# Fused score maxima with biases scaled ahead on ScalarE, and three reorderings, in a three-layer attention and mixer kernel (Trainium2, one core)

## The chip, the cores and the metric

One core of one Trainium2 chip. The metric is the device time of one execution in microseconds; before the change the median of three runs is 896.04 us (895.83 to 897.33). The engines are named as in the profile: PE (TensorE), DVE (VectorE), ACT (ScalarE), POOL (GpSimd) and SP, which queues the weight loads.

## What is computed

256 tokens of width 1024 pass through three layers, all in float32. The reference, cut to what matters here:

```python
def _rmsnorm(x, g):                       # per head for queries and keys
    return x * rsqrt(mean(x * x) + EPS) * g
...
# layer 1: convolution branch (a) and causal attention (b), 8 heads of 64
# layer 2: attention c with three branches, and windowed attention d with sinks
s_c   = q @ kc.T * d**-0.5 - slope * dist_c      # branch 0: 15 compressed keys
sc    = q @ ks.T * d**-0.5 - slope * dist        # branch 1: selected blocks
s_win = q @ kw.T * d**-0.5 - slope * dist        # branch 2: window
o = gate0 * o_cmp + gate1 * o_slc + gate2 * o_win
# attention d: window of 128, a learned sink joins the maximum and the sum
# each part is gated: y = o * silu(z)
# layer 3: retention, dilated attention, gates, and a squared-relu MLP
```

Every score thus is (query . key) times the query's own root-mean-square factor, plus a bias that depends on head and distance only (-1e30 where masked). The softmax needs the maximum of each row of that sum.

## The kernel before

**Products.** Activations lie transposed (channels on partitions). A float32 product is three matmuls in a faster format, high weight by high part, low weight by high part, high weight by low part. Weights come in units of 1 MB; ACT rounds a unit to its high part (`passing`, line 1402, which is called with the next group's name and does the units that are due by then), POOL subtracts to get the low part (`low`). For the units in PLACED POOL makes both parts. A product of 256 columns is two chunks of 24 matmuls (`chunk`), named `zb1.0`, `zb1.1` and so on.

**Narrow attention** (parts b, c, d) works in units of four heads by 128 queries. Part b has four units, part c twelve (two head groups, two query tiles, and branches 1, 2, 0 in each), part d four: in the list of `narrow_attention(PART["c"] + PART["d"], FILL_CD)` c units are 0 to 11 and d units 12 to 15. Keys are 128 in the first query tile and 256 in the second, 15 for branch 0. For each unit:

- PE `scores` (line 936; matmuls of L951 and L964) into two banks that every unit uses, so the next unit's scores wait until DVE has read these (`sc_free`).
- DVE `score_max` (line 1923): four passes L1946 (scores x query factor + bias), then one maximum over all of it (L1955, or L1958 with a few small steps for the sink), `mx_ready`.
- ACT `exps` (line 1485): four exponentials with sums (L1494). DVE `normalise` (line 1969, L1993) scales them, `p_ready`.
- PE `transposes` (L978), ACT copies them out (`transposed_out`, L1512), PE `mix` (L1009), DVE `mixed_out` (L2010).

The order of the units on each engine is written out by three functions named `narrow_attention`: PE, line 1087; ACT, line 1581; DVE, line 2099. On DVE step i is: normalise unit i, the gates named in the step's fill (`E:` items), mixed_out of unit i - 2, score_max of unit i + 2. On ACT: the tanh of those gates, exponentials of unit i + 1, the copies of unit i, late items (`L:`), weights. On PE: scores of i + 2, transposes of i, mix of i - 1, and the step's filling from the lists FILL_B and FILL_CD (gate projections zb, za, zc, zd, modulation ad, mod, and halves H: of the output product). In the first step PE does the transposes first and the scores of unit 2 behind them.

**Head norms.** For q and k groups ACT squares the projection (`head_squares`, line 1439), PE sums the squares (`head_sums`, line 903, L917; L921 for the compressed keys "cmp"), DVE makes a variance (`variance`, line 1838), ACT the root (`root`, line 1451), DVE the reciprocal (`head_norm_end`, line 1903). They use one bank in turn, so PE's sums of one group wait for the variance of the group before, and `variance` also waits until the group before is wholly done. Order: ..., qc0, qc1, qd0, cmp, qd1, kd. In the head of layer 2 PE does, behind the product kd: sums of qd1, the compressed values vc2, the scores of c unit 0 (line 1280), zc0's first half, the sums of kd, the scores of unit 1 (line 1283), zc0's second half. ACT's `head_squares("kd", ...)` first splits the weights due before kd (here zc1), and the table for the exponentials is loaded after kd's root (L1467 is a table load and a dummy).

**Layer 3's part a** (dilated attention, wide heads) already uses a fused pass in `score_max`, L1934: scores plus bias with an immediate scale of 1, and the row maximum as a by-product. In the trace it is CUSTOM_DVE_ANT_0 with DVE_READ_ACCUMULATOR2_ANT behind it; L1939 takes the maximum of three of them.

## Time and profile before

| | |
|---|---|
| median of 3 runs | 896.04 us (895.83 to 897.33) |
| the profiled execution | 893.14 us, its span 891.4 us |
| PE, busy and matmuls | 865.0 us, x6944 |
| PE weight loads | 819.1 us |
| DVE | 418.7 us, x967 |
| ACT | 456.8 us, x674 |
| POOL | 673.7 us, x552 |
| mean granted clock of PE | 0.997 of full speed |

The span cut in 40 slices of 22.3 us, each digit the busy tenths of the engine in that slice (9 is 90% or more), PEclk the granted clock in tenths:

```profile
PE   7999999998989999999999999999999999999997
PEld 6898899997878999889997799999999999999997
DVE  3899645635885666945464123131134652210001
ACT  3535667356565733353444556776335765544431
POOL 0987449758734799898768677768889899997880
PEclk9999999999999999999999999999999999999998
DMA  8855586884120398775765444445536555545421
```

The first layer's narrow attention lies at 76 to 125 us, the head of the second layer at 155 to 211, its narrow attention at 211 to 281, part a at 498 to 620. The busy time of PE counts matmuls from start to modelled end. "Idle before" in a row of a timeline is the time in which the engine did nothing ahead of that instruction, with what released it.

### The profile page before, as it was taken

The page shows a single profiled execution, that of the slowest core. Times are in us where ns is not written, and L with a number is a line of the kernel's source. Part 1 is how long each engine was busy: PE and PEld are TensorE (multiplying, and loading weights), DVE is VectorE, ACT ScalarE, POOL GpSimd, SP SyncE. Part 2 cuts the span into 40 slices and gives each one's busy share as a digit, 9 for nine tenths or more (in the row PEclk, how much of TensorE's full clock was granted, in tenths as well). Part 3 has the DMA queues.
Part 4 walks back from the last instruction along what each step waited for, and adds up shares of the span by engine and source line. Part 5 has one row for each costly group of instructions (what it writes and reads, how often), then busy time and mean ns, then how long its engine had stood idle before and what let it go on. Part 6 is the DMA issues. An engine that isn't in the chain of part 4 may idle for free.

```text
span 891.4 us, 16939 instructions
## 1 busy us (share of the span) xinstructions
PE 865.0 (97%) x6944; PEld 819.1 (92%) x6944; DVE 418.7 (47%) x967; ACT 456.8 (51%) x674; POOL 673.7 (76%) x552
## 2 busy tenths in 40 slices
PE   7999999998989999999999999999999999999997
PEld 6898899997878999889997799999999999999997
DVE  3899645635885666945464123131134652210001
ACT  3535667356565733353444556776335765544431
POOL 0987449758734799898768677768889899997880
PEclk9999999999999999999999999999999999999998
DMA  8855586884120398775765444445536555545421
GB/s 313 346 182 196 202 283 230 289 326 143 49 96 2 101 412 311 308 302 208 262 235 192 146 175 152 147 164 185 189 132 258 206 189 190 189 143 189 190 95 48
DMA packets 28484, 177.62 MB, mean 199 GB/s; under 512 B 3144, under 2 KB 5844, under 8 KB 8056
## 3 DMA queue, kind: packets, MB, share of 16 engines
q1 hardware_dynamic: 27112, 174.87, 53.8%
q10 hardware_dynamic: 1296, 1.68, 0.7%
q8 instruction: 55, 0.90, 0.4%
q14 instruction: 21, 0.17, 0.1%
HBM read 174.95 MB, written 3.43 MB: 200 GB/s over the span
## 4 chain that ended last, share of the span: by engine, by line
PE 92%; DVE 4%; ACT 2%; issue 1%; POOL 1%; DMA 1%; POOLq 0%; SPq 0%; DVEq 0%; ACTq 0%
PE proj L781 20%; PE proj L783 19%; PE proj L784 19%; PE proj L817 3%; PE proj L863 3%; PE proj L860 3%; PE proj L862 3%; PE mixed L1009 1%; PE proj L1130 1%; PE mixed L992 1%; PE scores L951 1%; PE transposed L978 1%; PE proj L841 1%; PE proj L843 1%; PE proj L844 1%
## 5 line engine op out<-in xcount | busy, mean ns | idle before, releaser
L683 POOL TENSOR_TENSOR w_lo<-raw,w_hi 128x512 fp32r<-128x512 f32 x348 | 445.2, 1322 | 123.6 <-ACT w_hi L1421 123.4
L783 PE MATMUL proj<-parts,w_lo 128*128 128x256 f32 x1016 | 284.4, 280 | 0.6 <-POOL w_lo L683 0.6
L781 PE MATMUL proj<-parts,w_hi 128*128 128x256 f32 x968 | 275.4, 285 | 0.5 <-POOL w_lo L683 0.3
L784 PE MATMUL proj<-parts,w_hi 128*128 128x256 f32 x968 | 270.4, 279 | 0.0
L1421 ACT ACTIVATE w_hi<-raw 128x2048 fp32r<-128x2048 f32 x84 | 160.9, 1915 | 108.5 <-DMA raw<-in_weights 59.0
L783 PEld LDWEIGHTS proj<-parts,w_lo 128*128 128x128 f32 x1016 | 191.1, 188 | 1.7 <-POOL w_lo L683 0.8
L781 PEld LDWEIGHTS proj<-parts,w_hi 128*128 128x128 f32 x968 | 181.9, 188 | 3.5 <-issue 2.1
L784 PEld LDWEIGHTS proj<-parts,w_hi 128*128 128x128 f32 x968 | 182.5, 189 | 0.0
L683 POOL TENSOR_TENSOR w_lo<-arena,w_hi 128x512 fp32r<-128x512 f32 (+2 forms) x56 | 67.7, 1258 | 29.0 <-ACT w_hi L1421 29.0
L1433 ACT ACTIVATE arena<-proj 128x512 f32<-128x512 f32 x32 | 18.9, 596 | 53.0 <-PE proj L784 36.3
L781 PE MATMUL proj<-hid_hi,w_hi 128*128 128x256 f32 x160 | 45.1, 282 | 0.0
L784 PE MATMUL proj<-hid_lo,w_hi 128*128 128x256 f32 x160 | 45.1, 282 | 0.0
L860 PE MATMUL proj<-w_hi,parts 128*128 128x512 f32 x112 | 45.0, 402 | 0.0
L783 PE MATMUL proj<-hid_hi,w_lo 128*128 128x256 f32 x160 | 44.9, 280 | 0.0
L863 PE MATMUL proj<-w_hi,parts 128*128 128x512 f32 x112 | 44.3, 396 | 0.0
L862 PE MATMUL proj<-w_lo,parts 128*128 128x512 f32 x112 | 44.3, 395 | 0.0
L2467 DVE SCALAR_TENSOR_TENSOR xT<-proj,mod,xT 128x256 f32<-128x256 f32 x8 | 3.9, 484 | 79.7 <-PE proj L784 79.7
L683 POOL TENSOR_TENSOR w_lo<-raw,w_hi_a 128x512 fp32r<-128x512 f32 x28 | 37.2, 1366 | 4.0 <-ACT w_hi_a L1421 3.9
L683 POOL TENSOR_TENSOR w_lo<-raw,w_hi_b 128x512 fp32r<-128x512 f32 x20 | 26.3, 1348 | 10.6 <-ACT w_hi_b L1421 10.5
L2487 DVE SCALAR_TENSOR_TENSOR scores<-proj,tmp 128x512 f32<-128x512 f32 x14 | 9.8, 699 | 44.1 <-ACT tmp L1805 44.1
L783 PEld LDWEIGHTS proj<-hid_hi,w_lo 128*128 128x128 f32 x160 | 30.3, 189 | 0.0
L784 PEld LDWEIGHTS proj<-hid_lo,w_hi 128*128 128x128 f32 x160 | 30.0, 188 | 0.0
(438 smaller groups left out, 2125.7 us busy)
## 6 DMA issues: line engine op xcount, KB each, us to landing
raw<-in_weights SPq DMA_DIRECT2D x106, 1024.0 KB, 5.0
arena<-in_weights SPq DMA_DIRECT2D x31, 1024.0 KB, 7.3
wide<-in_weights SPq DMA_DIRECT2D x9, 1024.0 KB, 6.9
probT<-in_weights SPq DMA_DIRECT2D x8, 1024.0 KB, 6.0
dil_lines<-dil_line SPq DMA_DIRECT2D x1, 2304.0 KB, 12.8
prob<-in_weights SPq DMA_DIRECT2D x2, 1024.0 KB, 5.6
dil_bias<-dil_lines SPq DMA_DIRECT2D x1, 1536.0 KB, 10.8
xT<-in_x SPq DMA_DIRECT2D x4, 256.0 KB, 5.9
```

The source lines that it names most:

```text
L683: nc.gpsimd.tensor_tensor(lo_slots[RAW_AT[n]][:, at], raw_slots[RAW_AT[n]][:, at], hi_slots[HI_AT[m]][:, at].bitcast(F32), ALU.subtract).t ...
L781: nc.tensor.matmul(dst, whi, h, start=first, stop=False)
L783: nc.tensor.matmul(dst, wlo, h, start=False, stop=False)
L784: last = nc.tensor.matmul(dst, whi, lo[:, k, :], start=False, stop=stop)
L817: last = nc.tensor.matmul(pair["banks"][i][:, S * j:S * j + S], w[low][:, k, P * j:P * j + P], parts[:, part, k, :], start=fresh, stop=fin ...
L841: nc.tensor.matmul(dst, parts[:, 0, k, at], whi[:, k, 0:n], start=first, stop=False)
L860: nc.tensor.matmul(banks[t], parts[:, 0, kk, at], whi[:, k, :], start=kk == 0, stop=False)
L862: nc.tensor.matmul(banks[t], parts[:, 0, kk, at], wlo[:, k, :], start=False, stop=False)
L863: last = nc.tensor.matmul(banks[t], parts[:, 1, kk, at], whi[:, k, :], start=False, stop=kk == KD - 1)
L1421: nc.scalar.activation(hi_slots[HI_AT[m]][:, 0:kt * w], raw_slots[RAW_AT[n]][:, 0:kt * w], ACT.Copy) \
L1433: nc.scalar.activation(dst, b[:], fn, scale=scale).then_inc(free_of(name), 1)
L2487: V.scalar_tensor_tensor(square, bank(name)[:], 0.0, r, ALU.max, ALU.mult).then_inc(free_of(name), 1)
```

## The change

It scales the biases of parts c and d on ACT by the root (the reciprocal of the query's factor), so that one fused pass on DVE, (scores + scaled bias) x factor with the row maximum, does what the pass and the wide maximum did. For that the root is kept in a tensor of its own, q_rms. The first query tile's scaled biases go to free columns of dil_bias (first_bias), the second's overwrite the table. Branch 0 of c keeps the old pass. The scaling copies of c stand on ACT in the head of layer 2, those of d inside the narrow attention at steps 2, 6, 7 and 12. Beside that PE's sums of kd stand ahead of the first scores, DVE's variance of cmp ahead of qd0's reciprocal, zc1's split on ACT behind the table load, and in layer 1 the scores of the third b unit behind the first half of zb1.

```diff
-FILL_B = [x.split() for x in ("zb1 ad0 L:mean E:zb0", ...
+FILL_B = [x.split() for x in ("zb1.0 S: zb1.1 ad0 L:mean E:zb0", ...
-    "N:kd E:zc0", "zc1.0 E:kd", ...
+    "S: N:kd E:zc0", "zc1.0 E:kd", ...
+SCALE_BEFORE, SCALE_BEHIND = {6: (0, 1), 12: (1, 1)}, {2: (0, 0), 7: (1, 0)}
...
+        q_rms = sb("q_rms", [P, 2, 2, 8])
+        first_bias = dil_bias[:].rearrange("p g h j -> p (g h j)")[:, 2048:3072].rearrange("p (a h j) -> p a h j", a=2, h=4)
...
+        def bias_of(part, at, qt, i):
+            f, b = divmod(i, 2)
+            return first_bias[:, at, i] if qt == 0 else dict(c=alibi, d=swa)[part][:, 2 * at + b + 4 * f, :]
...
@@ PE narrow_attention @@
-                    if not i:
-                        scores(units[2])
                     if i and UNITS[u - 1][3]:
                         mix(u - 1)
                     for name in fill[i]:
-                        between(name)
+                        if name == "S:":
+                            scores(units[2])
+                        else:
+                            between(name)
@@ PE, head of layer 2 @@
+            head_sums("kd")
             scores(PART["c"][0])
             chunk("zc0", "0")
-            head_sums("kd")
             scores(PART["c"][1])
@@ ACT @@
-                b = ready(name)
+                b = ready(name, name != "kd")
...
-                    nc.scalar.activation(rstd_of(name), rstd_of(name), ACT.Sqrt).then_inc(norm_sqrt, 1)
+                    nc.scalar.activation(root_of(name), rstd_of(name), ACT.Sqrt).then_inc(norm_sqrt, 1)
...
+            def scale_bias(part, at, qt):
+                act.wait_ge(norm_sqrt, NORM_AT[f"q{part}{at}"] + 1)
+                if qt:
+                    act.wait_ge(sem(f"{part}_bias"), 2 * at + 1)
+                elif part == "d":
+                    act.wait_ge(const_in, 16 * 2)
+                    act.wait_ge(sc_free, [u for u in PART["c"] if UNITS[u][4:6] == (at, 0) and UNITS[u][2]][-1] + 1)
+                for i in range(4):
+                    f, b = divmod(i, 2)
+                    i8 = 4 * qt + 2 * b + f
+                    last = nc.scalar.activation(bias_of(part, at, qt, i), bias_of(part, at, 1, i)[:, S - P * (qt + 1):S], ACT.Copy,
+                                                scale=q_rms[:, "cd".index(part), at, i8:i8 + 1])
+                last.then_inc(sem(f"{part}_bias"), 1)
...
+                    if u - PART["c"][0] in SCALE_BEFORE:
+                        scale_bias("d", *SCALE_BEFORE[u - PART["c"][0]])
                     transposed_out(u, range(key_tiles(u)))
+                    if u - PART["c"][0] in SCALE_BEHIND:
+                        scale_bias("d", *SCALE_BEHIND[u - PART["c"][0]])
...
             hidden_copy(0, "hidk")
+            for qt in range(2):
+                scale_bias("c", 0, qt)
             head_squares("qd0", fl(qdT[:, 0:2]))
...
             hidden_silu(1, "hTv", "c_v_b1")
+            for qt in range(2):
+                scale_bias("c", 1, qt)
             head_squares("qd1", fl(qdT[:, 2:4]))
...
             table(ACT.Exp)
+            passing("kd")
             narrow_attention(PART["c"] + PART["d"], FILL_CD)
@@ DVE @@
-                    dve.wait_ge(norm_done, n)
+                    dve.wait_ge(norm_done, NORM_AT["qc1"] + 1 if name == "cmp" else n)
...
+                if part == "d" or part == "c" and br:
+                    dve.wait_ge(sem(f"{part}_bias"), 2 * at + qt + 1)
+                    for i in range(4):
+                        f, bi = divmod(i, 2)
+                        i8 = 4 * qt + 2 * bi + f
+                        ins = V.tensor_tensor_reduce(out=e[:, i, 0:n], in0=sc[f][:, S * bi:S * bi + n], in1=bias_of(part, at, qt, i),
+                                                     scale=q_rstd[:, "bcd".index(part), at, i8:i8 + 1], scalar=-3e38,
+                                                     op0=ALU.add, op1=ALU.max, accum_out=s[:, 8 + i:9 + i])
+                    ins.then_inc(sc_free, 1)
+                    dve.wait_ge(sc_free, u + 1)
+                    if part == "c":
+                        V.tensor_reduce(s[:, 4:8], s[:, 8:12].unsqueeze(2), AX.X, ALU.max, negate=True).then_inc(mx_ready, 1)
+                        return
...
@@ DVE, head of layer 2: order of the calls @@
-qc0, first_half, qc1, first_half, variance qd0, end qd0, variance cmp, end cmp, vc2, variance qd1, end qd1, score_max 0, variance kd, end kd
+qc0, first_half, qc1, first_half, variance qd0, variance cmp, end qd0, end cmp, variance qd1, end qd1, variance kd, vc2, score_max 0, end kd
```

In d's units the small steps for the sink read the maximum of the four row maxima instead of a wide maximum (L1958).

## Rows read from the trace of the kernel before

**Rows 1.** Busy time by window: from:to, length, then engines' busy us, granted clock, DMA.
```profile
199.00:203.00 4.00, 3.64 (x31) 3.43 (x30) 0.20 (x1) 2.87 (x5) 2.65 (x3) 1.00 0.66 209
...
203.00:281.00 78.00, 67.91 (x665) 59.56 (x666) 60.44 (x180) 46.58 (x169) 50.76 (x54) 1.00 0.21 72
...
320.00:330.00 10.00, 10.00 (x88) 10.00 (x87) 8.18 (x9) 2.92 (x2) 10.00 (x9) 1.00 1.02 420
```

**Rows 2.** Timeline of PE, odd-even layer: start, length, instruction, [idle before, releaser].
```profile
203.42 1.02 PE L917 MATMUL sums<-small,sq 128*128 128x2 f32 x8 [0.78 <-DVE rstd L1851]
...
205.93 0.39 PE L1062 MATMUL proj<-parts,w_hi 128*128 128x256 f32 x1 [0.29 <-ACT arena L1449]
...
214.46 0.63 PE L978 MATMUL transposed<-cols,prob 128*128 128x128 f32 x4 [1.45 <-DVE prob L1993]
...
227.13 0.66 PE L978 MATMUL proj<-cols,prob 128*128 128x128 f32 x4 [0.74 <-DVE prob L1993]
...
237.32 0.66 PE L978 MATMUL transposed<-cols,prob 128*128 128x128 f32 x4 [0.95 <-DVE prob L1993]
...
250.65 0.66 PE L978 MATMUL proj<-cols,prob 128*128 128x128 f32 x4 [0.89 <-DVE prob L1993]
...
262.36 0.66 PE L978 MATMUL transposed<-cols,prob 128*128 128x128 f32 x4 [2.18 <-DVE prob L1993]
...
268.27 0.66 PE L1009 MATMUL mixed<-probT,arena 128*64 128x128 f32 x8 [0.76 <-DVE arena L2010]
```

**Rows 3.** Timeline of PE: the wait in the first layer, and a half product's end.
```profile
86.25 0.72 PE L964 MATMUL scores<-arena 64*128 64x128 f32 x8 [1.26 <-DVE prob L1946]
...
208.87 0.50 PE L917 MATMUL sums<-small,sq 128*128 128x2 f32 x4
```

**Rows 4.** Timeline of DVE: two scores units, 128 and 256 keys wide.
```profile
206.21 1.13 DVE L1946 SCALAR_TENSOR_TENSOR prob<-scores,q_rstd,arena 128x128 f32<-128x128 f32 x4
...
207.44 0.69 DVE L1955 TENSOR_REDUCE stat<-prob 128x4 f32<-128x512 f32 x1
...
222.54 1.66 DVE L1946 SCALAR_TENSOR_TENSOR wide<-scores,q_rstd,arena 128x256 f32<-128x256 f32 x4 [0.62 <-PE scores L964]
...
224.30 1.22 DVE L1955 TENSOR_REDUCE stat<-wide 128x4 f32<-128x1024 f32 x1
```

**Rows 5.** Timeline of DVE, part a: fused pass, first of three, and the small maximum.
```profile
498.79 0.29 DVE L1934 CUSTOM_DVE_ANT_0 wide<-scores,dil_bias 128x128 f32<-128x128 f32 x1 [0.79 <-PE scores L951]
...
499.54 0.16 DVE L1939 TENSOR_REDUCE stat<-stat 128x1 f32<-128x3 f32 x1
...
505.47 0.42 DVE L1934 CUSTOM_DVE_ANT_0 prob<-scores,dil_bias 128x256 f32<-128x256 f32 x1 [5.77 <-PE scores L951]
...
506.63 0.16 DVE L1939 TENSOR_REDUCE stat<-stat 128x1 f32<-128x3 f32 x1
```

**Rows 6.** Timeline of ACT: scaled copies of 256 columns, and a weight's high part.
```profile
286.44 0.84 ACT L1669 ACTIVATE x_gain_two<-proj,gain 128x256 fp32r<-128x256 f32 x2
...
203.44 1.89 ACT L1421 ACTIVATE w_hi<-raw 128x2048 fp32r<-128x2048 f32 x1
```

**Rows 7.** Timeline of ACT: the idle places that take the scaling.
```profile
189.70 0.60 ACT L1444 ACTIVATE sq<-proj 128x512 f32<-128x512 f32 x1 [2.64 <-PE proj L784]
...
199.81 0.60 ACT L1444 ACTIVATE sq<-proj 128x512 f32<-128x512 f32 x1 [3.71 <-PE sums L921]
...
225.87 0.60 ACT L1522 ACTIVATE arena<-proj 128x512 f32<-128x512 f32 x1 [2.12 <-PE proj L1065]
...
240.42 0.60 ACT L1512 ACTIVATE probT<-transposed 128x512 f32<-128x512 f32 x1 [2.49 <-PE mixed L1009]
...
265.46 0.60 ACT L1512 ACTIVATE probT<-transposed 128x512 f32<-128x512 f32 x1 [2.17 <-PE mixed L1009]
```

**Rows 8.** Timelines of ACT and DVE: the fifth unit's exponentials end, its normalising begins.
```profile
228.24 0.19 ACT L1494 ACTIVATION_READ_ACCUMULATOR wide<-wide,stat 128x1 f32 x1
...
228.68 0.17 DVE L1984 RECIPROCAL sums<-stat 128x4 f32<-128x4 f32 x1
```

More of the change, by code:

```diff
@@ L58 @@
 XW, XSTEP = S + 2, S + 16
-FILL_B = [x.split() for x in ("zb1 ad0 L:mean E:zb0", "za0 L:sq E:zb1 E:ad0 L:centre", "za1 E:za0 L:var", "ad1 B:wo0 L:scale")]
+FILL_B = [x.split() for x in ("zb1.0 S: zb1.1 ad0 L:mean E:zb0", "za0 L:sq E:zb1 E:ad0 L:centre", "za1 E:za0 L:var", "ad1 B:wo0 L:scale")]
 FILL_CD = [x.split() for x in (
-    "N:kd E:zc0", "zc1.0 E:kd", "zc1.1", "E:zc1", "modA zd0.0.0", "zd0.0.1 E:modA", "",
+    "S: N:kd E:zc0", "zc1.0 E:kd", "zc1.1", "E:zc1", "modA zd0.0.0", "zd0.0.1 E:modA", "",
     "zd0.1", "zd1.0 E:zd0", "", "zd1.1.0", "zd1.1.1", "L:y0", "H:0 E:zd1 L:y1", "H:1", "")]
+SCALE_BEFORE, SCALE_BEHIND = {6: (0, 1), 12: (1, 1)}, {2: (0, 0), 7: (1, 0)}
 PLACED = ("zd0", "zd1", *(f"wo1_{i}" for i in range(4)))
@@ L1907, in head_norm_end @@
                         dve.wait_ge(*evacuated(src))
-                    V.reciprocal(rstd_of(name), rstd_of(name)).then_inc(norm_done, 1)
+                    V.reciprocal(rstd_of(name), root_of(name)).then_inc(norm_done, 1)
                     return
@@ L1940, in score_max @@
                     return
-                for i in range(4):
+                if part == "d" or part == "c" and br:
[11 more added lines that the diff above has]
+                        return
+                for i in range(4) if part == "b" or part == "c" and br == 0 else ():
                     f, bi = divmod(i, 2)
                     h = 2 * (2 * at + bi) + f if part == "b" else 2 * at + bi + 4 * f
-                    bias = cmp_bias[:, qt, h, :] if part == "c" and br == 0 else (swa if part == "d" else alibi)[:, h, S - n:S]
+                    bias = cmp_bias[:, qt, h, :] if part == "c" else alibi[:, h, S - n:S]
                     i8 = 4 * qt + 2 * bi + f
@@ L1953, in score_max @@
                 dve.wait_ge(sc_free, u + 1)
-                if part == "b" or part == "c" and br:
+                if part == "b":
                     V.tensor_reduce(s[:, 4:8], e[:, :, 0:n], AX.X, ALU.max, negate=True).then_inc(mx_ready, 1)
@@ L1957, in score_max @@
                 top = st[:, S + 12 + 4 * (u % 3):S + 12 + 4 * (u % 3) + 4]
-                own.did(V.tensor_reduce(top, e[:, :, 0:n], AX.X, ALU.max, negate=True))
+                own.did(V.tensor_reduce(top, e[:, :, 0:n] if part == "c" else s[:, 8:12].unsqueeze(2), AX.X, ALU.max, negate=True))
                 own.settle()
@@ L2349, in _ @@
             first_half(1)
-            for name in ("qc0", "qc1", "qd0"):
+            for name in ("qc0", "qc1"):
                 variance(name)
                 head_norm_end(name, name, None, None)
-                if name[1] == "c":
-                    first_half(2 + int(name[2]))
+                first_half(2 + int(name[2]))
+            variance("qd0")
             variance("cmp")
+            head_norm_end("qd0", "qd0", None, None)
             head_norm_end("cmp", "kc2", kcn, "c_knorm_cmp_g")
+            variance("qd1")
+            head_norm_end("qd1", "qd1", None, None)
+            variance("kd")
             b = ready("vc2")
             V.tensor_tensor(vcn[0:NCMP, :], b[0:NCMP, 0:P], vb2, ALU.add).then_inc(free_of("vc2"), 1)
-            variance("qd1")
-            head_norm_end("qd1", "qd1", None, None)
             dve.wait_ge(*evacuated("vdgt"))
@@ L2363, in _ @@
             score_max(PART["c"][0])
-            variance("kd")
             head_norm_end("kd", "kd", None, None)
```

2 lines of the change are left out of this document (added).

## The prediction

> **What bounds the kernel now.** I read the page first. TensorE (PE) is busy 865.0 of 891.4 us and the granted clock stays at full speed but for the last slice, so a change can only pay where PE's queue stands still. Of the forty slices the 10th and the 12th read 8 for PE instead of 9, where DVE is high: the second layer's narrow attention. The list of who waits for whom, cut to 199 to 281 us, names DVE as the one that ends nearly every wait of PE. Busy time by window gives the size: 82 us hold 3.64 + 67.91 = 71.55 us of PE, so 10.45 us stand empty [rows 1]. In the same 78 us DVE is busy 60.44, ACT 46.58 and POOL 50.76: none is full, it is a ring in which the scores of one unit, their maximum on DVE, the exponentials on ACT, the normalising on DVE and the transposes on PE follow each other, with halves of the gate projections as PE's filling. PE's timeline shows the eight largest holes [rows 2]: 0.78 and 0.29 in front of the first scores, 1.45 at the first transposes, then 0.74, 0.95, 0.89, 2.18 and 0.76. They add up to 8.04; some 2.4 us lie in holes of 0.6 and less. In the first layer's attention one hole stands, 1.26 us, at the third unit's scores, released by DVE's pass over the second's [rows 3]. All other slices but the first and the last read 9, so what is gained should be kept.
>
> **First layer.** Half of zb1's product is put ahead of the third scores. A half product is 24 matmuls: zc0's first half starts at 205.93 [rows 2] and the next instruction behind it starts at 208.87 [rows 3], 2.94 us. That covers 1.26, so the hole closes. Price: these scores end some 1.6 us later than now. On DVE a gate of 0.7 us stands before their use anyway, and DVE then waits for PE's later work, so the lateness dies there. Its weight must be split by then: the projection now starts right behind these scores and waits for nothing. Gain 1.26, I take 1.25.
>
> **Head of the second layer.** The compressed keys' variance no longer waits for qd0's reciprocal, which hangs behind ACT's square-root table. It can run when its sums are there, long before, and the wait of 0.78 for it [rows 2] goes. The sums of kd stand ahead of the first scores instead of behind zc0's first half: 0.35 us of PE moved, but kd's root, its table load for the exponentials and thus the first exponentials come about 3 us sooner. For this ACT no longer splits zc1 (1.89 us [rows 6]) before kd's square. The split is not gone: it now stands behind the table load and right in front of the first exponentials. My placing, each step as long as its kind is now: kd's product ends at 203.42 - 0.78 = 202.64; sums of qd1 to 203.65; kd's square and copy on ACT to 204.3, beside vc2; sums of kd to 204.5; variance and root 0.5, to 205.05; table and its dummy 1.5, to 206.6; the split to 208.5; four exponentials of 1.65 to 210.1. PE meanwhile: first scores to 205.2, zc0's half to 208.1, second scores to 208.8; DVE's second maximum ends at 210.2, zc0's other half at 211.6. The first maximum is ready near 206.7, so the split delays the exponentials by 1.8 us, but DVE can't normalise before 210.2. It is hidden with 0.1 us to spare. POOL gets zc1 at 208.5 instead of 205.4 and has it at 213.5; PE wants it at 215.7. The first transposes come at 211.6 instead of 214.46. The wait for kd's copy (0.29) goes because the square and copy now run during vc2 and these sums. Gain 0.78 + 0.29 + 1.45 = 2.5 us.
>
> **Scores units.** Twelve units (eight of part c, four of d) change. Now: four passes and a maximum over all, 207.44 + 0.69 - 206.21 = 1.92 us at 128 keys and 224.30 + 1.22 - 222.54 = 2.98 at 256 [rows 4]. After: four fused passes that give their own maximum, and a maximum of four numbers. The trace has the fused pass only in part a, with an immediate scale: three and the gap behind take 499.54 - 498.79 = 0.75 and 506.63 - 505.47 = 1.16 [rows 5], so four would take 0.96 and 1.51, and the small maximum 0.16. That is the low bound: 1.12 and 1.67. Here the scale is a column of SBUF, as in today's passes, whose four take 1.13 and 1.66 [rows 4]. With as much a pass and 0.11 for the gap and read-out the unit is 1.40 and 1.93, which I take, as these passes have the same operands; it saves 0.5 and 1.05. The far bound adds the read-out of 0.08 in full to each and no overlap: 1.9 and 2.5. DVE saves 6 x 1.55 = 9.3 us in all. What PE gets of it:
> The wait of 0.74 at 227.13: the exponentials in front of it end at 228.43 and DVE begins at 228.68 [rows 8] for the unit whose transposes come next, so DVE was late by 0.25 only; the rest hangs on zc1's end, tanh and exponentials. For 0.74 and the 0.2 behind it I take 0.25.
> The wait of 0.95: DVE runs without a stop from 222.5 to there and three cheaper units (1.05 + 0.5 + 0.5) lie in it. I take 0.85.
> 0.89: two wide units in front, 2.1 saved. All of it goes, 0.9.
> 2.18: between unit 13's scores and these transposes lie one wide unit and a normalising on DVE. It falls by 1.05.
> 0.76: 1.5 saved in front, the tanh of zd1 also ends sooner, 0.6.
> Sum 3.65. Of the 2.4 us of small holes 0.6 at the very end (the last but one output) stays; I take 0.85.
>
> **Scaling on ACT.** 32 copies. A pair of 256 columns with a scale column takes 0.84, one alone 0.48, so each further one 0.36 [rows 6]: four are 1.5 us; four of 128 lie between nothing and 1.5, I take 1.1. The two groups for part c (2.6 each) fall where ACT idles 2.64 and 3.71; those for d (1.1 or 1.5 each) where it idles 2.12, 2.49, about 2.2 and 2.17 [rows 7]. Cost nothing. If the cover is gone, the dearest is the last, ahead of the tanh of zd1 and the 0.76 wait: at most 1.5 us.
> These copies read SBUF, the pair in the row reads PSUM. The Trainium skill (VectorE: DVE Perf Modes, the section on the TRN2 errata) charges an ACT instruction 52 cycles more from SBUF than from PSUM; an estimate by it is some 0.04 us for each of 32, so 0.17 on the last group, and the sum would be 0.1 us smaller. No row here shows it.
>
> **Sum.** 1.25 + 2.5 + 3.65 + 0.85 = 8.25 us. The profiled execution took 893.14 (span 891.4), which becomes 884.9; it ran 2.9 below the median of the runs shown, 896.04. Taken from that median: 887.8.
>
> **Rivals.**
> Dear fused pass: at the far bound a wide unit saves 0.5 and a narrow one nothing, 3 us on DVE. The head and first layer keep their 3.75, the ring gives about 1.7: 890.6. For: a column scale on this pass appears nowhere in the trace. 0.17.
> Cheap fused pass and shorter rests: the low bound saves 0.28 more a unit, the 2.18 wait falls by another 0.28 and the small holes close: 10.5 in all, 885.5. 0.06.
> Given back later: at 320 to 330 us DMA is at 1.02 and POOL at 10.0 [rows 1]. PE eight microseconds sooner could meet weights that aren't split; then most goes and the time is 894.5 to 896. Against: PE has no hole there, and each of these loads waits in SP's queue for PE's own progress, so they move along. 0.07.
> Slower: the fused pass with a column scale falls into a slow form. Place: twelve units on DVE, in the ring. It decides from a pass of 0.41 us (128) and 0.68 (256), against 0.24 and 0.38 now seen with an immediate; to eat the other gains too it must reach 0.45 and 0.75. At 0.6 and 1.05 DVE gains 13 us of work, less 3.75: 905. 0.05.
> Nothing but the reorderings: the units' gain is swallowed by ACT (tanh, exponentials, copies in one queue): 892. 0.06.
> By matmul records PE's holes are 10.45 us. The Trainium skill (Trainium Kernel Development and Optimization, Best Practices) says that matmul busy time misleads, since matmuls are pipelined, and to go by LDWEIGHTS. In this stretch those are busy 3.43 + 59.56 us of 82 [rows 1], so 19 us are open, and the ring, once no longer held by DVE, could give up to 8.5 us more than my bound: 880. Against: rows back to back have both engines taken, and the fixed order of PE's queue sets what can move. 0.02.
>
> **How the numbers follow.** Forecast 0.57. A measurement of this kernel can tell 0.2%, 1.8 us, from no change. Faster: the forecast, the dear and the cheap pass, the reorderings alone, the pipelining case and some of the given-back one: 0.89. Same 0.06. Slower 0.05. Range 885.0 to 892.5: it holds the forecast, both bounds of the fused pass and the case of 892, 0.85 together less their edges.
>
> **What would show it.** First exponentials about 3 us sooner, right behind a high part of 1.9; no wait of the qd1 sums; first transposes near 211.6 less the first layer's 1.25; fused passes about 0.28 and 0.42 apart; largest hole left about 1.1 us, at the transposes of unit 12; PE's idle from 199 to the end of attention near 3.5 instead of 10.45. It is wrong if a fused pass takes over 0.6 us, if ACT's scaling stands between a maximum and its exponentials, or if PE waits for POOL after 290 us.

## The result, and the profile after

The changed kernel takes 884.66 us (median of 4 runs, 884.18 to 885.23), the kernel before 896.25 in the same comparison (4 runs, 895.83 to 897.33): a ratio of 0.9868, 95% interval 0.9853 to 0.9883, 11.6 us less. Forecast was 887.8 within 885.0 to 892.5; the result lies 0.34 us below the lower end. The profiled execution took 884.18 (span 882.4). The sum of holes, set against the profiled execution of the kernel before (893.14), gave 884.9. In what follows, a "fall" is a stretch in which TensorE's granted clock is at the lower of its two levels, 1.2 instead of 2.4 GHz, and the mean granted clock is that of a whole execution, as a share of full speed.

The page of the changed kernel: the span, the busy line, PE's slices, the granted clock by slice, and the shares of the chain.

```profile
span 882.4 us, 17028 instructions
...
PE 863.6 (98%) x6944; PEld 817.8 (93%) x6944; DVE 408.9 (46%) x1015; ACT 468.2 (53%) x706; POOL 674.2 (76%) x552
...
PE   7999999999989999999999999999999999999997
...
PEclk9999999999999999999999999999999999999998
...
PE 95%; DVE 2%; ACT 1%; issue 1%; POOL 1%; DMA 1%; POOLq 0%; SPq 0%; DVEq 0%; ACTq 0%
```

Before, the 10th and the 12th slice of PE read 8; now only the 12th does. Busy time by window, the counterpart of [rows 1]:

```profile
199.00:203.00 4.00, 4.00 (x42) 3.81 (x41) 1.44 (x7) 2.78 (x9) 3.75 (x4) 1.00 0.89 317
203.00:281.00 78.00, 73.60 (x715) 65.81 (x714) 53.81 (x229) 57.21 (x192) 50.80 (x55) 1.00 0.19 65
320.00:330.00 10.00, 10.00 (x88) 10.00 (x87) 6.70 (x7) 3.84 (x2) 10.00 (x8) 1.00 1.00 410
```

In the first two windows PE is busy 77.60 us instead of 71.55; in the second DVE is busy 53.81 instead of 60.44 and ACT 57.21 instead of 46.58 (the window stays where it was, so it now holds some 8 us more of what comes behind the attention). At 320 to 330 us PE still has no hole, with POOL at 10.00 and DMA at 1.00: nothing is given back there.

PE's timeline, the rows with a wait of 0.3 and more from the first transposes to the end of attention (cf. [rows 2]), and in front of them the first transposes:

```profile
209.73 0.60 PE L990 MATMUL transposed<-cols,prob 128*128 128x128 f32 x4
...
211.96 1.13 PE L976 MATMUL scores<-arena 64*128 64x256 f32 x8 [0.49 <-DVE prob L1996]
213.41 0.66 PE L990 MATMUL proj<-cols,wide 128*128 128x128 f32 x4 [0.32 <-DVE wide L2043]
225.63 0.66 PE L990 MATMUL proj<-cols,wide 128*128 128x128 f32 x4 [0.66 <-DVE wide L2043]
...
254.69 0.66 PE L990 MATMUL transposed<-cols,prob 128*128 128x128 f32 x4 [1.18 <-DVE prob L2043]
...
260.60 0.66 PE L1021 MATMUL mixed<-probT,arena 128*64 128x128 f32 x8 [0.83 <-DVE arena L2060]
...
270.90 1.10 PE L1021 MATMUL mixed<-probT,arena 128*64 128x128 f32 x16 [0.63 <-DVE scores L2060]
```

The waits of 1.26, 0.78, 0.29 and 1.45 are gone, 2.18 has become 1.18, and the three of 0.7 to 0.95 in between have become one of 0.66; the one of 0.76 is 0.83 now. Another wait, in front of unit 14's transposes, is gone too:

```profile
272.76 0.66 PE L978 MATMUL proj<-cols,prob 128*128 128x128 f32 x4 [0.80 <-DVE prob L1993]
```

This is a row of the kernel before; the prediction counted it among the holes of 0.6 and less. The last row of the changed kernel is the mix that stood at 279.57 before: 8.67 us sooner.

The timeline of DVE, one unit of 128 keys and one of 256 (in each the first pass, its read-out and the small maximum; cf. [rows 4]):

```profile
203.46 0.35 DVE L1983 CUSTOM_DVE_ANT_0 prob<-scores,dil_bias,q_rstd 128x128 f32<-128x128 f32 x1 [0.51 <-PE scores L976]
203.74 0.08 DVE L1983 DVE_READ_ACCUMULATOR2_ANT stat<- 128x1 f32 x1
...
204.67 0.16 DVE L1989 TENSOR_REDUCE stat<-stat 128x4 f32<-128x4 f32 x1
...
213.67 0.47 DVE L1983 CUSTOM_DVE_ANT_0 prob<-scores,arena,q_rstd 128x256 f32<-128x256 f32 x1
214.07 0.08 DVE L1983 DVE_READ_ACCUMULATOR2_ANT stat<- 128x1 f32 x1
...
215.40 0.16 DVE L1989 TENSOR_REDUCE stat<-stat 128x4 f32<-128x4 f32 x1
```

From start to start a pass takes 0.27 and 0.40 (the next stand at 203.74 and 214.07), the unit 1.37 and 1.89, where 1.40 and 1.93 were taken. ACT, at the head (table load, split, first exponential), and one group of four scaling copies:

```profile
203.03 1.28 ACT L1480 ACT_TABLE_LOAD   x1
204.32 0.20 ACT L1480 ACTIVATE stat<-cols 128x1 f32<-128x1 f32 x1
204.56 1.92 ACT L1434 ACTIVATE w_hi<-raw 128x2048 fp32r<-128x2048 f32 x1
206.38 0.39 ACT L1507 ACTIVATE prob<-prob,stat 128x128 f32<-128x128 f32 x1
...
219.01 1.27 ACT L1524 ACTIVATE dil_bias<-arena,q_rms 128x128 f32<-128x128 f32 x4
```

The first exponential starts at 206.38 instead of 211.37. Of these 4.99 us, 1.88 were there by the end of the first layer (the wait for POOL's low part at 136.30 stands at 134.42), so the head gave 3.1, right behind the split, as forecast.

The granted clock of the changed kernel is full up to 875 us. From 875.8 on, where the last two groups of matmuls begin, it is at the lower level. The kernel before also ends at the lower level, but from 886.3 on, where its last matmuls are all but done. From the last wait for ACT to the end of the span the changed kernel takes 7.80 us (874.60 to 882.4), the kernel before 7.33.

```profile
0.00:875.00 875.00, 861.35 (x6936) 815.88 (x6936) 406.85 (x1011) 467.19 (x703) 672.94 (x551) 1.00 0.55 202
876.00:882.00 6.00, 1.85 (x8) 1.55 (x8) 1.88 (x3) 0.39 (x1) 1.27 (x1) 0.50 0.47 175
```

So a mean clock of 0.996 or 0.997 need not hold any fall before the end; a fall that loses 1.7 us of 890 takes another 0.002 off it.

### The profile page after: what moved, and what is told of

It is laid out like the page before. It is cut to its first block, busy times and chain, and to the rows that moved or that the text cites. A ratio compares the mean times of both kernels' runs of the same rounds, so it can differ in the third digit from the quotient of the medians.

```text
span 882.4 us, 17028 instructions
## 1 busy us (share of the span) xinstructions
PE 863.6 (98%) x6944; PEld 817.8 (93%) x6944; DVE 408.9 (46%) x1015; ACT 468.2 (53%) x706; POOL 674.2 (76%) x552
## 4 chain that ended last, share of the span: by engine, by line
PE 95%; DVE 2%; ACT 1%; issue 1%; POOL 1%; DMA 1%; POOLq 0%; SPq 0%; DVEq 0%; ACTq 0%
PE proj L793 20%; PE proj L795 19%; PE proj L796 19%; PE proj L829 4%; PE proj L874 3%; PE proj L872 3%; PE proj L875 3%; PE mixed L1021 1%; PE scores L976 1%; PE transposed L990 1%; PE proj L1074 1%; PE proj L1143 1%; PE mixed L1004 1%; PE scores L963 1%; PE proj L1077 1%; PE proj L1076 1%
## 5 line engine op out<-in xcount | busy, mean ns | idle before, releaser
L795 PE MATMUL proj<-parts,w_lo 128*128 128x256 f32 x1000 | 279.4, 279 | 0.6 <-POOL w_lo L695 0.6
L793 PE MATMUL proj<-parts,w_hi 128*128 128x256 f32 x952 | 270.3, 284 | 0.6 <-POOL w_lo L695 0.4
L796 PE MATMUL proj<-parts,w_hi 128*128 128x256 f32 x952 | 265.8, 279 | 0.0
L795 PEld LDWEIGHTS proj<-parts,w_lo 128*128 128x128 f32 x1000 | 188.1, 188 | 1.7 <-POOL w_lo L695 0.8
L793 PEld LDWEIGHTS proj<-parts,w_hi 128*128 128x128 f32 x952 | 179.0, 188 | 3.4 <-issue 2.2
L796 PEld LDWEIGHTS proj<-parts,w_hi 128*128 128x128 f32 x952 | 179.0, 188 | 0.0
L793 PEld LDWEIGHTS proj<-hid_hi,w_hi 128*128 128x128 f32 x160 | 30.2, 188 | 0.0
```

What stands on the lines that cost most here:

```text
L793: nc.tensor.matmul(dst, whi, h, start=first, stop=False)
L795: nc.tensor.matmul(dst, wlo, h, start=False, stop=False)
L796: last = nc.tensor.matmul(dst, whi, lo[:, k, :], start=False, stop=stop)
```

## The experiments

Three stretches of PE's timeline serve as rulers below: from the wait for POOL at 134 to 137 us to the first transposes of part c (the head), from there to the last mix's wait (the ring), and from the third layer's last wait for ACT's copy to the wait for ACT at the very end (the tail). Each starts and ends at PE's own instructions, so it leaves out when the first weights arrive, which differs by some tenths from run to run (the first wait is 5.6 to 6.5 us). What comes between that first wait and the head scatters more, by 1.5 us among profiles of the same code there. In the kernel before they are 78.16, 65.11 and 265.03; in the changed one 75.31, 61.17 and 264.09.

**The kernel before, again (no edit).**

> The kernel before, unchanged, run again with a profile. The question: its runs shown take 895.8 to 897.3 us, its profiled execution 893.14. Theory A (single executions of it scatter by some 3 us, and the profiled one was a quick one): this profiled execution takes 895 to 897, and its trace shows where the 3 us lie, as more idle time of PE around the holes of 199 to 281 us or as transfers that land later. Theory B (the profiled execution is quicker as such): 893 again and the timed ones 896. Ratio to the kernel before 1.000 in either.

Measured: 895.85 median of 12 runs (893.84 to 897.78), ratio 0.9991 (0.9978 to 1.0003). The profiled execution took 894.07 and has the waits of the first trace to 0.1 us. Single executions scatter, and they scatter with the mean granted clock: the five at 0.997 took 893.84 to 894.12, the six at 0.995 and 0.996 took 895.82 to 896.16, the one at 0.992 took 897.78. So Theory A holds in that the profiled execution of [rows 1] was a quick one, although by its own time this one fits Theory B's 893 better than Theory A's 895 to 897. An execution like the five at 0.997 is called undisturbed below. Where the 3 us lie this trace doesn't show, since it is of a quick one too: its clock is full up to the last product, as in the first.

**The three parts alone.** The first layer:

```
- FILL_B: "zb1 ad0 ..."          scores(units[2]) behind the first transposes
+ FILL_B: "zb1.0 S: zb1.1 ad0 ..."   (FILL_CD starts with "S:")
```

> The kernel before with only the first layer's part of the change: zb1's half in front of the third scores. By my prediction 1.25 us faster than before (ratio 0.9986), all of it at the hole of 1.26. Rival: 1.9 us faster (0.9979), because the end of the first layer's projection on DVE came 1.9 us sooner in the changed kernel; then the later weight split or the smaller waits behind give the other 0.65. Null: 0, if the gain is taken back at the next gate.

Measured: 896.24 (12 runs, 893.5 to 897.16), ratio 0.9999 (0.9988 to 1.0010): nothing, though the hole is gone from the trace, and the head begins 0.9 us sooner (135.53 instead of 136.44 in e0). Its mean clock is 0.992 to 0.995 in all twelve. The trace shows where that went: two falls of the granted clock to the lower level, 1.2 GHz. PE's timeline with two of its waits, and the window behind each:

```profile
202.69 1.02 PE L917 MATMUL sums<-small,sq 128*128 128x2 f32 x8 [0.77 <-DVE rstd L1852]
...
262.91 1.12 PE L978 MATMUL transposed<-cols,prob 128*128 128x128 f32 x4 [2.19 <-DVE prob L1994]
```

```profile
203.00:209.00 6.00, 5.78 (x44) 5.39 (x44) 2.79 (x10) 2.24 (x4) 4.32 (x4) 0.72 0.51 180
262.00:267.00 5.00, 4.09 (x40) 3.76 (x42) 4.60 (x14) 1.84 (x9) 0.00 (x0) 0.66 0.44 180
```

The last column but two is the granted clock: 0.72 over 6 us and 0.66 over 5 are 1.7 us of PE's time lost in each. PE was busy without a stop from 192 to 201.9, then stood in the wait of 0.77, and the clock fell at 204.7, 2 us behind its end; the other fall begins at 262.7, in the last tenths of the wait of 2.19. In the two profiles of the kernel before the clock stays at 2.4 GHz through the same holes.

The head:

```
+ head_sums("kd")            in front of scores(PART["c"][0]), not behind zc0's half
+ ready(name, name != "kd")  and passing("kd") behind the table load
+ compressed variance waits for qc1's end; variance("cmp") in front of qd0's end
```

> The kernel before with only the reorderings at the head of the second layer (kd's sums first, compressed variance sooner, the split of zc1 behind kd's table load, the DVE order that belongs to it); scores units as before. By my prediction 2.5 us faster than before (ratio 0.9972). Rival, the dear DVE ring: DVE's second maximum, 1.92 instead of 1.40 us a unit, now ends last, and the transposes come 1.0 us later than in the changed kernel: 1.5 us faster (0.9983). Other rival: 3.5 us or more, if these parts carry what the sum of 8.25 missed.

Measured: 892.47 (10 runs, 891.41 to 894.15), ratio 0.9962 (0.9951 to 0.9974), 3.4 to 3.6 us by the medians, the number of the second rival. But its two quickest executions (891.41 and 891.59, at 0.998) lie 2.3 to 2.7 below the undisturbed ones of e0, near the 2.5 forecast; the rest is the clock that the median of the kernel before has lost. In the trace the head is 75.87 instead of 78.08 in e0, so 2.2 us, with 0.22 of the first transposes' wait left: the second maximum still takes the unfused unit's 1.92 us [rows 4]. The ring is 1.3 longer, with one fall of the clock at 262 to 265.

The fused units and the scaling, with the old order of the first layer and head:

```
- scalar_tensor_tensor x4; tensor_reduce over all
+ tensor_tensor_reduce x4 with accum_out; tensor_reduce over 4; scale_bias on ACT
```

> The kernel before with only the fused scores units and ScalarE's scaling of the biases; order of the first layer and of the head as before. By my prediction 3.65 + 0.85 = 4.5 us faster than before (ratio 0.9950). Rival, parts overlap: the ring gains more when it starts later, 5.5 to 6.5 us. Rival, the 2.9 us by which usual executions of the kernel before lie above its profiled one sit in this ring: 7 us (0.992).

Measured: 888.95 (6 runs, 887.93 to 892.15), ratio 0.9932 (0.9911 to 0.9952), 7.1 us. The ring is 60.97 instead of 65.08: 4.1 us by holes, against 4.5 forecast. So the second rival's number came, but not for its reason: the other 3 us lie neither in the ring nor in the head (78.06). One of them turned up in the tail, below; against undisturbed executions the quickest of this kernel gains 5.2 to 5.9 (887.93 against 893.14 and 893.84), so the other two are mostly clock that the median of the kernel before has lost.

**Idle work in the holes.** 48 products in front of seven waits:

```
+ for _ in range(extra): matmul(t[:, 0:P], ident, ident)   before the wait for p_ready
```

> The kernel before with idle work for PE in its holes: in seven places right in front of the waits of 0.74 to 2.18 us that PE stands in, 48 products of the identity with itself that write a PSUM region which PE writes anew right behind; no result changes and no hole is gained, since the products run while PE would wait. Theory A (the 3 us by which the usual execution lies above the profiled one are falls of the granted clock behind these holes, 1.7 us for each): executions above 895 disappear, all lie near 893 to 894.5, the mean clock is 0.997 or more in all: median 893.7, ratio 0.9973. Theory B (the falls have nothing to do with the holes, or are not what makes the scatter): median 896 and the same scatter, 893 to 898. Cost of the filling itself, if the products outlast the wait: up to 0.3 us a place, 1 us in all.

Measured: 900.23 (6 runs), ratio 1.0041 (1.0027 to 1.0055). A product took 0.24 us, so 9 and 15 of them, 2.2 and 3.6 us, outlasted waits of 1.45 and 2.18, and three of the places were off by a unit. Neither theory's time came; the mean clock was 0.998 in four of six, 0.996 in two. With the right lengths and places:

> The kernel before with PE's holes filled again, this time by the length that a product showed in the first attempt (0.24 us each, which made that filling up to 1.4 us too long a place): 3 products in front of qd1's sums, 5 in front of the first transposes, 2, 3, 3, 7 and 2 in front of units 3, 6, 9, 12 and 13. They end before the wait does, so no time is lost or gained by them. Theory A (falls of the clock behind holes make the scatter): nearly all executions at 893 to 894.5 with a mean clock of 0.997 or more, median 893.8 (ratio 0.9970). Theory B (falls come whatever PE does in the holes): median 896 to 896.8 like the kernel before, and its scatter.

Measured: 894.35 (11 runs, 893.86 to 894.87), ratio 0.9980 (0.9971 to 0.9988). The mean clock is 0.997 or 0.998 in all eleven; of the kernel before, beside it, in 2 of 15. PE's timeline, the filling (L980) and the wait that is left at unit 12, and the window of the ring:

```profile
260.22 1.83 PE L980 MATMUL transposed<-cols 128*128 128x128 f32 x14
262.48 0.66 PE L987 MATMUL transposed<-cols,prob 128*128 128x128 f32 x4 [0.43 <-DVE prob L2002]
```

```profile
203.00:281.00 78.00, 74.12 (x714) 65.09 (x713) 60.55 (x181) 46.56 (x170) 50.72 (x54) 1.00 0.21 74
```

The transposes of unit 12 still come when DVE lets them (262.48; 262.40 in e0). No work is done sooner, and yet the median falls by 1.6 us and the scatter from over 3 us to 1: the falls of the clock behind the holes made the scatter (Theory A, though the median is 0.5 above its 893.8). This is about half of the 3.1 us that the sum missed. The 1 us of scatter that is left doesn't follow the mean clock: the executions at 0.998 took 894.54 to 894.87, those at 0.997 893.86 to 894.35.

**One part undone in the changed kernel.** The first layer's:

> The changed kernel with the first layer's part undone. By the sum of holes 1.25 us slower than the changed kernel: 885.9. Alone on the kernel before this part gave nothing (896.24 against 896.09), its executions having lost clock more often. Theory A: without the large holes of the ring there is nothing for the clock to fall behind but the 1.26 hole, so 885.9 to 886.5 with a mean clock of 0.996 to 0.997. Theory B (the part is worth nothing anywhere): 884.7.

Measured: 886.06 (4 runs, 885.42 to 886.68), ratio to before 0.9881 (0.9867 to 0.9896): 1.4 us slower than the changed kernel's 884.66, clock 0.998 in all. The times were measured in different comparisons, and the intervals of the ratios overlap; the slowest of the changed kernel's eight executions in two comparisons took 885.36, the quickest of these 885.42. Theory A, with a higher clock than it had. The traces say the same: from the end of the first wait to the wait for POOL 130.6 us pass on average in the eight profiles that have the hole (129.96 to 131.38) and 129.4 in the ten that don't (128.50 to 130.00), 1.2 less.

The head's:

> The changed kernel with the reorderings at the head of the second layer undone. By the sum of holes 2.5 us slower than the changed kernel: 887.2. Theory A: the holes at the head (0.8, 0.3, 1.4) stay and some executions lose clock there, 1.7 us each time: lowest 887, median 888 to 889, scatter of 2 us or more. Theory B: no more clock lost than in the changed kernel, 887.2 within 0.5.

Measured: 888.06 (4 runs, 887.92 to 888.64), ratio 0.9905 (0.9891 to 0.9919): 3.4 slower. The clock was 0.995 to 0.998, but the scatter of 2 us that Theory A wanted didn't come: two executions at 0.998 took 887.92 and 888.10, two with clock lost 888.02 and 888.64. The trace has a fall at 204 to 208 us and the head at 79.54, 1.5 above e3's. Between the theories: no large scatter, but all of it 0.7 us or more above the 887.2.

The fused units (the kernel before with both reorderings, so the buffer `q_rms` is missing too, which is worth 1.0 us by e12 below):

> Both reorderings, the first layer's and the head's, without the fused scores units. By the sum of holes 4.5 us slower than the changed kernel: 889.2; by the two parts alone (0 and 3.6 below 896.09) 892.5. Theory A: the hole of 2.2 us stays and clock is lost behind it in most executions: lowest 889.5 to 890, median 891 to 892. Theory B: 889.2 with a scatter below 1 us.

Measured: 892.56 (6 runs, 890.5 to 893.76), ratio 0.9950 (0.9935 to 0.9965): 7.9 slower than the changed kernel, of it 1.0 the buffer. The two at 0.997 took 890.50 and 890.74, the other four 892.1 to 893.76. The trace has a fall at 259 to 263 us, which begins 0.2 behind the 2.19 wait. Theory B is out; Theory A had the falls right, and both its figures 0.5 us too low.

**Is the scaling covered?** Before each of part d's four scalings:

```
+ for i in range(4): activation(spare[:, 8 * at + 4 * qt + i], ident[:, 0:9], Copy, scale=...)
```

> The changed kernel with four more copies of 9 columns on ScalarE in front of each of the four scalings of part d, into a spare place: some 0.2 us each, 0.8 a group, 3.2 in all; no result changes. By my prediction the scaling is covered by ScalarE's idle places and only the last group, ahead of zd1's end, may show: the same time as the changed kernel, 884.7, or up to 0.8 more. Rival (the ring has become bound by ScalarE): 1.6 to 3.2 us more, 886.3 to 887.9.

Measured: 885.13 (4 runs, 884.08 to 885.3), ratio 0.9876 (0.9862 to 0.9890). A group of the added copies takes 0.86 us in the trace, so 3.4 in all; from the wait for POOL to the last mix 136.70 us pass instead of 136.48. (This ruler decides, since the tail is 0.36 us quicker with the added buffer, below.) So the scaling is covered, with 0.8 us of room or nearly so in each of the four places.

**The place of the split.** `ready("kd")` and no `passing("kd")`, all else as changed:

> The changed kernel with the split of zc1 put back in front of kd's square on ScalarE (kd's sums and the compressed variance stay ahead). By my placing the square then runs 1.9 us later, PE waits for it in front of kd's sums, and the first exponentials come as late as before: 1.0 to 1.9 us slower than the changed kernel, 885.7 to 886.6. Rival: the first scores are held up behind kd's sums by the full split and more than before, so that all of the head's gain and more is gone: 888 or above. Other rival: the split is hidden in either place, 884.7.

Measured: 887.23 (4 runs, 885.82 to 887.84), ratio 0.9901 (0.9883 to 0.9919), 2.6 slower. PE's timeline shows the wait for kd's square:

```profile
203.28 0.61 PE L929 MATMUL sums<-small,sq 128*128 128x2 f32 x4 [1.03 <-ACT sq L1457]
```

The clock falls behind it at 204 to 208 us, the head is 77.97 instead of 75.31. The wait itself is the 1.0 of the lower bound, the rest the fall: the one execution at a mean clock of 0.997 took 885.82, 1.2 above the changed kernel, the other three 886.64 to 887.84.

**A new order.** One half of zd1's product behind unit 13's scores:

```
- FILL_CD: "zd1.1.0", "zd1.1.1", "L:y0"
+ FILL_CD: "", "zd1.1.0 zd1.1.1", "L:y0"
```

> The changed kernel with one half of zd1's product moved behind the scores of unit 13 and the transposes of unit 11, so that DVE, which stood 1.05 us for these scores, gets them some 1.4 us sooner and the wait of 1.18 in front of unit 12's transposes goes. Of it 0.5 comes back in front of unit 11's transposes, which DVE's normalising then ends. Theory: 0.5 to 0.7 us faster than the changed kernel, 884.0. Rival: the exponentials of unit 12 end at 251.45 whatever PE does and hold its normalising, and the half moved makes zd1's end late: 884.7 to 885.5.

Measured: 884.32 (4 runs, 883.36 to 884.69), ratio 0.9868 (0.9854 to 0.9882): not told apart from the changed kernel. So it ran again, beside the changed kernel:

> The changed kernel with one half of zd1's product behind unit 13's scores, once more, beside the changed kernel in the same comparison. In the first run 884.32 against 884.66 of another day's chip. Theory: 0.3 to 0.7 us faster than the changed kernel beside it. Rival: equal within 0.2.

> The changed kernel once more. 884.2 to 885.3, mean clock 0.996 or more in all; if it has falls of the clock too, some executions at 886 to 887.

Measured: 883.91 (4 runs, 883.69 to 884.04; ratio to before 0.9857, 0.9842 to 0.9872) and 885.11 for the changed kernel (4 runs, 884.57 to 885.36; 0.9870, 0.9855 to 0.9885). The executions don't overlap, the intervals of the ratios do. The trace explains 0.7 of the 1.2: from the wait for POOL to the last mix 135.75 us instead of 136.42. PE's timeline in the new order:

```profile
249.38 1.14 PE L976 MATMUL scores<-arena 64*128 64x256 f32 x8
250.80 0.61 PE L990 MATMUL proj<-cols,prob 128*15 128x128 f32 x4 [0.29 <-DVE prob L2043]
...
254.79 0.66 PE L990 MATMUL transposed<-cols,prob 128*128 128x128 f32 x4
```

The wait of 1.18 is gone and 0.29 came back one unit earlier. The other half of the difference lies ahead of the head, where the edit changes nothing (135.25 against 135.93), so only the 0.7 can be put down to the order. The changed kernel had no execution below a mean clock of 0.996 in either comparison.

**The tail.** The seven first profiles without the new buffer `q_rms` show 265.03 us (one 265.02) in the tail, the six with it 264.08 or 264.09; e9, which reserves 576 bytes more, shows 263.73. The timeline has no wait of PE in between. The edit:

```
+ q_rms = sb("q_rms", [P, 2, 2, 8])      behind q_rstd, never used
```

> The kernel before with the change's new buffer of 128 bytes a partition reserved and not used: every buffer behind it lies 128 bytes further on, nothing else differs. Question: in the last 265 us before the end, which the change doesn't touch and where PE never waits, all seven profiles without the new buffer show 265.03 us from the first part-a wait to the last and all with it 264.09. Theory A (where the buffers lie sets it): 264.09 there, some 0.95 us faster than before, ratio 0.9990. Theory B (it is the instructions that the change adds or something they trigger): 265.03 there, ratio 1.000.

Measured: 894.76 (12 runs, 892.16 to 896.37), ratio 0.9977 (0.9965 to 0.9989). PE's timelines, the two ends around the 107 us ahead of the tail and the tail itself, of the kernel before, the changed one, and this one:

```profile
511.76 0.91 PE L951 MATMUL scores<-arena 128*128 128x128 f32 x6 [0.73 <-issue]
...
884.07 0.61 PE L891 MATMUL sums<-cols,wide 128*128 128x2 f32 x4 [0.68 <-ACT wide L1473]
```

```profile
503.30 0.91 PE L963 MATMUL scores<-arena 128*128 128x128 f32 x6 [0.73 <-issue]
...
874.60 0.61 PE L903 MATMUL sums<-cols,wide 128*128 128x2 f32 x4 [0.69 <-ACT wide L1486]
```

```profile
516.02 0.91 PE L952 MATMUL scores<-arena 128*128 128x128 f32 x6 [0.73 <-issue]
...
887.32 0.61 PE L892 MATMUL sums<-cols,wide 128*128 128x2 f32 x4 [0.69 <-ACT wide L1474]
```

372.31, 371.30 and 371.30 us. Theory A: where the buffers lie, and nothing else, is worth 1.0 us here. Why a matmul's time depends on it stays open. The executions also show the clock's steps well: two at 0.997 and 0.998 took 892.2, four at 0.995 took 893.4 to 894.1, six at 0.993 took 895.5 to 896.4. The profiled one of them, at 0.993, has two falls in its trace (206.7 and 264.7). Read so, one fall costs 1.4 us and two 3.6. The median falls by 1.8 beside the kernel before; the rulers show 1.0 of it, and the 0.8 that is left is not explained.

**The first layer with filled holes.**

> The kernel before with the holes of the second layer's ring filled and the first layer's part of the change. Alone this part gave nothing (896.24 against 896.09, with clock lost in every execution); filled holes alone gave 894.35. Theory A (the 1.26 us are gained, and two falls of the clock behind the second layer's holes took them back): 893.0 to 893.2, with a mean clock of 0.997. Theory B (the part is worth nothing before the fused passes): 894.3.

Measured: 892.85 (5 runs, 892.6 to 893.88), ratio 0.9959 (0.9945 to 0.9973), clock 0.998 in four and 0.996 in one: 1.5 us below e8 (in another comparison; by the ratios 0.0021, 1.9 us). Theory A: the part is worth its hole once the clock isn't lost behind the later ones.

## Why the prediction was wrong

The mechanisms and the direction were right, and the sum came near against its own execution: 884.9 forecast, 884.18 profiled, 884.66 median. The step that failed is the last one of the sum, "Taken from that median: 887.8". It took the 2.9 us by which the usual execution of the kernel before lies above its profiled one for something that the change leaves alone. Most of them, 1.6 us by e8 and some 2 by the undisturbed executions of e0, are falls of the granted clock behind PE's holes (e1, e8, e12, e13), and the change closes most of the holes. A second term was put at nothing without a word: the new buffer moves what lies behind it, and that alone is worth 1.0 us (e12). Together they make up the 3.1 us by which the result lies below 887.8. With the holes filled by idle work alone the kernel before drops from 895.93 to 894.35 (e8), and its undisturbed executions take 893.8 to 894.1 (e0).

That 884.9 came near its own execution is in part luck. Between the two profiled executions 9.0 us of span lie: 1.88 up to the head, 2.85 in the head, 3.94 in the ring, 0.07 in the 107 us ahead of the tail and 0.94 in the tail, less 0.2 between ring and part a and less 0.5 at the very end, where the clock fell sooner. The sum had none of four of these: the buffer's 1.0 and a start that was 0.5 quicker in this execution, and against them the 0.2 and the 0.5. They leave 0.8.

The sum of holes by its terms, from the rulers:

- First layer, 1.25 taken: 1.4 (886.06 less 884.66, e5), 1.5 (894.35 less 892.85, e13), and 1.2 by the mean of the traces. Alone it was worth nothing (e1), which no row of [rows 3] could tell.
- Head, 2.5 taken: 78.16 less 75.31 is 2.85. The placing in the prediction had it (214.46 to 211.6 is 2.86), the sum only added the three waits. The first transposes were to come at 211.6 less 1.25, 210.35; they came at 209.73, and the 0.6 between is the first layer's: its end came 1.88 sooner (1.4 by the hole, the rest by a quicker start of this execution). Alone the head gives 2.2 (e2): the last of it needs the shorter second maximum. The placing of the split behind the table load was worth 2.6 us (e10), 1.0 as a wait and the rest as clock, which no row of [rows 2] told.
- Ring, 3.65 and 0.85 taken: 65.11 less 61.17 is 3.94. The fused pass was sized right (1.37 and 1.89 a unit, 1.40 and 1.93 taken); what PE got of it was 0.6 less. The 0.74 and the 0.2 behind it became 0.66 (0.25 taken), the 0.95 and 0.89 went (0.85 and 0.9 taken), the 2.18 fell by 1.0 (1.05 taken). What failed here is the term for the 0.76 wait, of which 0.6 was to go: it is 0.83. The prediction let it hang on DVE's passes in front. DVE's timeline, the kernel before and the changed one, shows that DVE itself stood idle in front of it, for ACT's tanh of zd1, so a cheaper pass could give nothing:

```profile
267.10 0.69 DVE L2021 SCALAR_TENSOR_TENSOR arena<-arena,proj 128x512 f32<-128x512 f32 x1 [0.73 <-ACT arena L1522]
```

```profile
259.43 0.69 DVE L2071 SCALAR_TENSOR_TENSOR arena<-arena,proj 128x512 f32<-128x512 f32 x1 [1.19 <-ACT arena L1550]
```

Of the small holes 0.85 was to go. Those of 0.26 and 0.31 are 0.49 and 0.32; what went is the one of 0.80 at 272.76, which the prediction's list of the eight largest passed over (it has one of 0.29 instead, and the 0.63 at the end is over 0.6 too). That this term came out near, at about 0.6, is luck. PE's idle time from 199 to the end of attention is 4.4 us (68.60 busy of the 73 to 272), 3.5 was forecast.
- Scaling, nothing taken: nothing found (e9). The groups take 1.27 (128 columns) and 1.70 (256) where 1.1, a choice, and 1.5 were taken; by [rows 6] four of 256 come to 0.84 + 2 x 0.36 = 1.56. The Trainium skill (VectorE: DVE Perf Modes, the section on the TRN2 errata) gave an estimate of 0.04 us more for each copy that reads SBUF instead of PSUM; 1.70 is 0.14 above 1.56, 0.035 a copy, which agrees with it.

Together 1.4 + 2.85 + 3.94 = 8.2 where 8.25 was taken. Beside it stand the two things that no term had: 1.0 us from the place of the buffers (e12), and the clock, 896.25 less about 894.0 for an undisturbed execution (e0), 2.2 (filling the holes alone gave 1.6, e8). That makes 11.4 of the 11.6 measured. The terms come from different comparisons and traces, so they need not add up to better than some tenths.

The rivals. The dear pass, the reorderings alone and the slow form are excluded by the rows of DVE. Given back later: from 270.90 to 503.30 there pass 232.40 us, before from 279.57 to 511.76 232.19; e0, the same kernel, has 232.93 there, so nothing is shown to be given back. The case of 880 (by the rule of the Trainium skill's Trainium Kernel Development and Optimization, Best Practices, to judge the distance from the roofline by MFU, the share of peak arithmetic, and LDWEIGHTS busy share and not by matmul busy share) didn't come: weight loads are busy 65.81 of 78 us in the ring's window, 12 us are open by them, and only the matmuls' holes moved the end. The cheap pass forecast 885.5, nearest to the result, but for a cause that the DVE rows exclude: a near hit for the wrong reason.

## What to carry to other kernels

Set a sum of holes against an undisturbed execution, and read each execution's mean granted clock before taking the median for the same thing: where the matmul engine stands still for 0.8 to 2.2 us in a busy stretch, part of the scatter is clock lost behind these holes, and it goes with them. A part that closes one hole may show nothing until the others are closed. The bare shift of the layout (the new buffer reserved and not used) belongs among the controls when a tenth of a per cent is argued over.

## What was not expected of the hardware

- The granted clock fell to its lower level behind waits as short as 0.77 and 1.03 us (e1, e10), with PE busy all the time before, in some executions of a kernel and not in others: of 17 executions of the kernel before beside e12, nine had a mean clock of 0.994, four 0.995, three 0.996, one 0.997 (893.75, the quickest). It began between 0.2 us ahead of a wait's end (e1, the 2.19) and 2.8 behind it (e6, the 0.82, with one of 0.29 in between). Each fall costs 1.3 to 1.6 us of the head or the ring in the traces (79.54 against 78.06; 66.44 against 65.11). What decides whether it comes stays open.
- Idle products kept it up: 25 products of 0.24 us whose results nothing uses made the kernel 1.6 us faster (e8), and none of its eleven executions had a mean clock below 0.997.
- 128 bytes a partition of shift in SBUF made the same matmuls 0.36% quicker in the tail (264.09 against 265.03, e12), and 704 bytes, in e9 and beside its added copies, 0.49% (263.73). Why stays open.
